# The up projection's tile pairs as seven block products of 132 token columns in place of eight

## The edit

For pairs 2 to 21 of each layer, the chunk's weights are seen as a 2x2 block matrix: the even and the odd blocks of 128 inputs against the gate and the value features. The tokens are seen as two halves of 132 columns. Gate and value of both halves are made by Strassen's method in Winograd's form: seven block products, each of four products over 128 inputs with 132 columns, in place of eight. Four sums of weight blocks (128 x 512 elements each) are made for each pair, two by GpSimd and two by VectorE, into two alternating buffers; the four sums of token blocks are made once a layer. The seven products lie in three of VectorE's banks: three, two and two. VectorE adds them together into GV, which holds gate and value of the pair in SBUF; ScalarE copies one product out first, and also computes the newest tap of the convolution with its bias, which VectorE did before. The old taps of the samples are multiplied once a layer by GpSimd. The last transposes of the gate columns wait for the last sum and the last tap.

```diff
+PLAIN_UP = 2
+PAIRS = KD // 2
+HT = NT // 2
...
+        GV = zf[:, 0:4 * (2 + 3 * HT)].rearrange("p (b r t) -> p b r t", b=2, r=2)
+        first_product = zf[:, 1592:1592 + HT]
+        old_taps = zf[:, 1724:1724 + NB * KF].rearrange("p (s f) -> p s f", s=NB)
+        old_taps1 = zf[:, 1900:1900 + NB * KF].rearrange("p (s f) -> p s f", s=NB)
+        WS = vpf[:, 0:4096].rearrange("p (b j k n) -> p b j k n", b=2, j=4, k=PAIRS)
...
+        XS = sgf[:, 0:4 * PAIRS * HT].rearrange("p (j k t) -> p j k t", j=4, k=PAIRS)
...
+        def up_weights(L, f):
+
+            m = L * NCH + UP_AT[L] + f
+            w = ring[:, m % SLOTS, 0:KD * 256].rearrange("p (k j n) -> p j k n", k=KD, j=2)
+            return {(i + 1, j + 1): w[:, i, j:KD:2, :] for i in range(2) for j in range(2)}
+
+        def x_quarter(x, j, n):
+
+            return x[:, j - 1:KD:2, HT * (n - 1):HT * n]
...
+                    def weight_sums(f):
+
+                        m = L * NCH + UP_AT[L] + f
+                        pool.wait_ge(weights_in[m % SLOTS], slot_count(m))
+                        pool.wait_ge(weights_used, SLOTS + m)
+                        w, out = up_weights(L, f), WS[:, f % 2]
+                        pool.tensor_tensor(out[:, 2], w[1, 1], w[2, 1], ALU.subtract).then_inc(w_diff_ready, 1)
+                        pool.tensor_tensor(out[:, 0], w[2, 1], w[2, 2], ALU.add).then_inc(w_sum_ready, 1)
+
+                    await_(act_freed, act_jobs(L, "conv", 1))
+                    await_(rows_out, L * 80 + 80)
+                    await_(cmp_out, L * 16 + 16)
+                    tap = [cvT[:, 16 + j, :].unsqueeze(1).broadcast_to([P, NB, KF]) for j in range(2)]
+                    pool.tensor_tensor(old_taps, cvT[:, 0:16:2, :], tap[0], ALU.mult)
+                    link(pool.tensor_tensor(old_taps1, cvT[:, 1:16:2, :], tap[1], ALU.mult))
+                    pool.tensor_tensor(old_taps, old_taps, old_taps1, ALU.add).then_inc(old_ready, 1)
+                    await_(normed, L * 3 * KD + 2 * KD)
+                    pool.tensor_tensor(XS[:, 2], x_quarter(xn, 2, 2), x_quarter(xn, 1, 2), ALU.subtract).then_inc(x_diff_ready, 1)
+                    for f in range(PLAIN_UP, KF):
+                        weight_sums(f)
...
-                for f in range(KF):
+                for f in range(PLAIN_UP):
...
-                pe.wait_ge(act_freed, act_jobs(L, "up", KF))
+                def product(region, lhs, rhs):
+
+                    for k in range(PAIRS):
+                        last = mm(region, lhs[:, k, :], rhs[:, k, :], k, PAIRS)
+                    return last
+
+                for f in range(PLAIN_UP, KF):
+                    next_chunk()
+                    w, s = up_weights(L, f), WS[:, f % 2]
+                    done = L * (KF - PLAIN_UP) + f - PLAIN_UP + 1
+                    bank = dve_bank()
+                    product(bank[:, 0:HT], w[1, 1], x_quarter(xn, 1, 1))
+                    product(bank[:, HT:2 * HT], w[1, 2], x_quarter(xn, 2, 1))
+                    if f == PLAIN_UP:
+                        pe.wait_ge(x_sums_ready, L + 1)
+                    pe.wait_ge(w_second_ready, done)
+                    product(bank[:, 2 * HT:3 * HT], s[:, 1], XS[:, 1]).then_inc(dve_ready, 1)
+                    bank = dve_bank()
+                    pe.wait_ge(w_sum_ready, done)
+                    product(bank[:, 0:HT], s[:, 0], XS[:, 0])
+                    pe.wait_ge(w_diff_ready, done)
+                    if f == PLAIN_UP:
+                        pe.wait_ge(x_diff_ready, L + 1)
+                    product(bank[:, HT:2 * HT], s[:, 2], XS[:, 2]).then_inc(dve_ready, 1)
+                    bank = dve_bank()
+                    pe.wait_ge(w_fourth_ready, done)
+                    product(bank[:, 0:HT], s[:, 3], x_quarter(xn, 2, 2))
+                    product(bank[:, HT:2 * HT], w[2, 2], XS[:, 3]).then_inc(dve_ready, 1)
+
+                pe.wait_ge(tapped, L * KF + KF)
+                pe.wait_ge(gate_summed, L * SUMMED + SUMMED)
...
-                            pe.wait_ge(dve_freed, dve_jobs(L, "up", kk + 1)) if o == 0 else None
+                            pe.wait_ge(gated_done, L * KF + kk + 1) if o == 0 else None
...
+                def newest_tap(f):
+
+                    fn(cv[:, f % 2, :], GV[:, f % 2, 0, 2:2 + NT], ACT.Identity, scale=cvT[:, 18, f:f + 1], bias=cvT[:, 19, f:f + 1]).then_inc(tapped, 1)
+
+                act_.wait_ge(rows_out, L * 80 + 80)
+                act_.wait_ge(cmp_out, L * 16 + 16)
+                for f in range(PLAIN_UP):
                     bank = take(base)
-                    if f >= 2:
-                        act_.wait_ge(conved, L * KF + f - 1)
-                    fn(GX[:, f % 2, 2:2 + NT], bank[:, 0:NT]).then_inc(gate_copied, 1)
+                    fn(GV[:, f, 0, 2:2 + NT], bank[:, 0:NT]).then_inc(gate_copied, 1)
                     fn(gcol[:, :, f], bank[:, SEQ - 2:NT]).then_inc(act_freed, 1)
                     if f == 0:
                         std(L, 1)
-                    if f >= 1:
-                        gelu(f - 1)
+                act_.wait_ge(gate_summed, L * SUMMED + 1)
+                newest_tap(0)
+                act_.wait_ge(gate_copied, L * 2 + 2)
+                newest_tap(1)
+                gelu(0)
+                for f in range(PLAIN_UP, KF):
+                    act_.wait_ge(dve_ready, up_bank(L, f, 0))
+                    fn(first_product, bankV[(V_AT[L]["up"] + PLAIN_UP + 3 * (f - PLAIN_UP)) % BANKS][:, 0:HT]).then_inc(first_copied, 1)
+                    gelu(f - 1)
+                    act_.wait_ge(gate_summed, L * SUMMED + f)
+                    fn(gcol[:, :, f], GV[:, f % 2, 0, SEQ:2 + NT])
+                    newest_tap(f)
...
+                dve.memset(GV[:, :, 0, 0:2], 0.0)
+                x = {(j, n): x_quarter(xn, j, n) for j in (1, 2) for n in (1, 2)}
+                dve.wait_ge(normed, L * 3 * KD + 2 * KD)
+                link(tt(XS[:, 0], x[1, 2], x[1, 1], SUB))
+                link(tt(XS[:, 1], x[2, 2], XS[:, 0], SUB))
+                tt(XS[:, 3], x[2, 1], XS[:, 1], SUB).then_inc(x_sums_ready, 1)
+
+                def more_weight_sums(f):
+
+                    m = L * NCH + UP_AT[L] + f
+                    done = L * (KF - PLAIN_UP) + f - PLAIN_UP + 1
+                    w, out = up_weights(L, f), WS[:, f % 2]
+                    dve.wait_ge(weights_in[m % SLOTS], slot_count(m))
+                    dve.wait_ge(w_diff_ready, done)
+                    tt(out[:, 1], w[2, 2], out[:, 2], SUB).then_inc(w_second_ready, 1)
+                    dve.wait_ge(w_second_ready, done)
+                    tt(out[:, 3], w[1, 2], out[:, 1], SUB).then_inc(w_fourth_ready, 1)
 
                 def conv(f):
-                    dve.wait_ge(gate_copied, L * KF + f + 1)
-                    if f == 0:
-
-                        dve.wait_ge(act_freed, act_jobs(L, "up", 1))
-                        tt(GX[:, 0, 2:2 + NT], GX[:, 0, 2:2 + NT], rstd[:], MUL)
-                        link(tt(gcol[:, :, 0], gcol[:, :, 0], rstd[:, SEQ - 2:NT], MUL))
-                    if f >= 2:
-                        dve.wait_ge(ff_gelu, L * KF + f - 1)
-                    x, c = GX[:, f % 2, :], cv[:, f % 2, :]
-                    tap = [cvT[:, 16 + j, f:f + 1] for j in range(4)]
-                    old = cvT[:, 0:16, f].rearrange("p (s j) -> p s j", j=2)
-                    link(ts(c, x[:, 2:2 + NT], tap[2], tap[3], MUL, ADD))
-                    stt(c[:, 0:SEQ], x[:, 1:1 + SEQ], tap[1], c[:, 0:SEQ], MUL, ADD)
-                    link(stt(c[:, SEQ:NT], old[:, :, 1], tap[1], c[:, SEQ:NT], MUL, ADD))
+
+                    dve.wait_ge(tapped, L * KF + f + 1)
+                    x, c = GV[:, f % 2, 0, :], cv[:, f % 2, :]
+                    tap = [cvT[:, 16 + j, f:f + 1] for j in range(2)]
+                    link(stt(c[:, 0:SEQ], x[:, 1:1 + SEQ], tap[1], c[:, 0:SEQ], MUL, ADD))
                     stt(c[:, 0:SEQ], x[:, 0:SEQ], tap[0], c[:, 0:SEQ], MUL, ADD)
-                    stt(c[:, SEQ:NT], old[:, :, 0], tap[0], c[:, SEQ:NT], MUL, ADD).then_inc(conved, 1)
+                    tt(c[:, SEQ:NT], old_taps[:, :, f], c[:, SEQ:NT], ADD).then_inc(conved, 1)
 
                 def gated(f):
+                    dve.wait_ge(ff_gelu, L * KF + f + 1)
+                    if f < PLAIN_UP:
+                        bank = take(base)
+                        if f == 0:
+                            link(tt(tg[:, 0, :], tg[:, 0, :], rstd[:], MUL))
+                        tt(act[:, f, :], tg[:, f % 2, :], bank[:, 0:NT], MUL).then_inc(dve_freed, 1)
+                        dve.wait_ge(dve_freed, base + n[0])
+                        dve.sem_inc(gated_done, 1)
+                    else:
+                        tt(act[:, f, :], tg[:, f % 2, :], GV[:, f % 2, 1, 2 + HT:2 + 3 * HT], MUL).then_inc(gated_done, 1)
+
+                dve.wait_ge(gate_copied, L * 2 + 1)
+                dve.wait_ge(act_freed, act_jobs(L, "up", 1))
```

(97 more changed lines are left out.)

## The program it belongs to

```python
D_MODEL, D_FF = 1024, 2816
...
    up = rmsnorm(h, g_ffn) @ w_up
    gp, val = jnp.split(up, 2, axis=-1)
    ext = jnp.concatenate([conv_prefix.astype(gp.dtype), gp], axis=1)
    conv = conv_b
    for j in range(CONV_W):
        conv = conv + conv_w[j] * ext[:, j:j + T]
    h = h + (jax.nn.gelu(conv) * val) @ w_down
```

## Baseline

| | |
|---|---|
| time, median of three runs | 1131.0 us (1128.04 to 1136.82) |
| span of the profiled execution, which is its own time | 1135.0 us |
| TensorE products (PE) busy | 1101.8 us, 97% |
| TensorE weight loads (PEld) busy | 910.0 us, 80% |
| VectorE (DVE) busy | 476.3 us, 42% |
| ScalarE (ACT) busy | 288.9 us, 25% |
| GpSimd (POOL) busy | 167.9 us, 15% |
| moved by DMA | 162.27 MB, 143 GB/s |
| share of the chain that ended last | PE 86%, DVE 8%, ACT 2% |

### Profiler output for the unedited kernel

One profiled execution on the slowest core, in us unless ns is written; L12 is line 12 of the kernel. 1 busy time (PEld: TensorE's weight loads), 2 busy tenths in 40 slices (PEclk: granted clock), 3 DMA queues, 4 the chain that ended last, 5 costly groups with the idle time before them and its releaser, 6 DMA issues.

```text
span 1135.0 us, 16873 instructions
## 1 busy us (share of the span) xinstructions
PE 1101.8 (97%) x6495; PEld 910.0 (80%) x6495; DVE 476.3 (42%) x1201; ACT 288.9 (25%) x931; POOL 167.9 (15%) x290
## 2 busy tenths in 40 slices
PE   7999999999999999999999999999999999999996
PEld 5888776688888888888888778767888888888885
DVE  5999616523422222242435863472334222210032
ACT  4446334401211111110344462352112111100021
POOL 4763601003000000106003623000000000010000
PEclk9999998999999999999999999999999999999998
DMA  9654853146555553444555368323355555444441
GB/s 245 188 146 105 251 166 92 61 147 161 148 148 149 148 148 102 134 138 150 185 158 149 112 173 275 69 93 101 125 148 146 149 148 148 126 128 143 130 145 39
DMA packets 240833, 162.27 MB, mean 143 GB/s; under 512 B 25708, under 2 KB 234848, under 8 KB 240674
## 3 DMA queue, kind: packets, MB, share of 16 engines
q1 hardware_dynamic: 230946, 145.50, 44.6%
q0 software_dynamic: 5056, 13.50, 4.0%
q10 hardware_dynamic: 4752, 2.20, 0.8%
HBM read 157.94 MB, written 7.58 MB: 146 GB/s over the span
## 4 chain that ended last, share of the span: by engine, by line
PE 86%; DVE 8%; ACT 2%; issue 2%; DMA 1%; SPq 1%; DVEq 0%; ACTq 0%
PE bank_act L705 40%; PE bank_dve L705 37%; DVE kT L1827 1%; PE bank_dve L1021 1%; PE bank_act L1096 1%; PE bank_o L1111 1%; DVE pcw L1834 1%; DVE Sf L1816 1%; PE bank_o L1063 1%; DVE vpast L1830 1%; DVE vpast L1824 1%; DVE Sf L1831 1%; DMA R<-in_x_prompt_dram 1%; PE bank_act L895 1%; PE bank_o L1107 0%
## 5 line engine op out<-in xcount | busy, mean ns | idle before, releaser
L705 PE MATMUL bank_act<-xn,ring 128*128 128x264 f32 x1568 | 368.8, 392 | 2.7 <-DVE xn L1791 1.8
L705 PEld LDWEIGHTS bank_act<-xn,ring 128*128 128x128 f32 x1568 | 300.1, 193 | 60.3 <-issue 6.3
L705 PE MATMUL bank_dve<-R,ring 128*128 128x264 f32 x704 | 157.6, 386 | 0.0
L705 PE MATMUL bank_dve<-xn,ring 128*128 128x264 f32 x672 | 156.4, 386 | 0.0
L705 PEld LDWEIGHTS bank_dve<-R,ring 128*128 128x128 f32 x704 | 133.4, 190 | 22.5
L705 PEld LDWEIGHTS bank_dve<-xn,ring 128*128 128x128 f32 x672 | 127.7, 190 | 21.8
L2011 DVE TENSOR_SCALAR PT<-GX,PT 128x264 f32<-128x264 f32 x44 | 18.4, 417 | 200.5 <-ACT GX L1254 200.4
L1254 ACT ACTIVATE GX<-bank_act 128x264 f32<-128x264 f32 x44 | 17.2, 391 | 269.0 <-PE bank_act L705 269.0
L654 POOL DMA_DIRECT2D out_dram<-kall x2 | 1.1, 548 | 445.4 <-ACT kall L1254 445.4
L1254 ACT ACTIVATE xn<-hT 128x264 f32<-128x264 f32 x32 | 13.6, 423 | 202.7 <-DVE hT L2030 150.5
L1254 ACT ACTIVATE PT<-bank_act 128x10 f32<-128x10 f32 (+4 forms) x94 | 29.5, 314 | 127.8 <-PE bank_act L705 123.8
(11 more groups left out here) (373 smaller groups left out, 1358.9 us busy)
## 6 DMA issues: line engine op xcount, KB each, us to landing
ring<-in_w_up_dram SPq DMA_DIRECT2D x88, 512.0 KB, 5.1
ring<-in_w_in_dram SPq DMA_DIRECT2D x28, 1024.0 KB, 6.0
ring<-in_w_down_dram SPq DMA_DIRECT2D x32, 704.0 KB, 4.6
ring<-in_w_glu_dram SPq DMA_DIRECT2D x16, 512.0 KB, 4.4
ring<-in_w_o_dram SPq DMA_DIRECT2D x8, 1024.0 KB, 5.1
ring<-in_w_ple_gate_dram SPq DMA_DIRECT2D x8, 1024.0 KB, 5.2
PT<-in_cache_cmp_dram SPq DMA_DIRECT2D x64, 64.0 KB, 2.6
ring<-in_w_a_dram SPq DMA_DIRECT2D x8, 512.0 KB, 7.0
```

Source lines behind the costliest of these rows:

```text
L705: ins = pe.matmul(out, lhsT, rhs, start=(k == 0), stop=(k == nk - 1))
```

## Forecast, written ahead of the run

TensorE was taken to bound the kernel where the change acts: 1131 us before, minus 33 for fewer columns, plus 6 for starts and ends of two layers, gives 1104 us, range 1095 to 1124.

## Timing with the edit

The kernel now needs 1.5% less time.

The kernel now takes 1114.7 us (median of 4 runs, 1112.93 to 1116.2) against 1132.4 us before (4 runs): a ratio of 0.985, interval 0.982 to 0.988, 17.7 us less. That is inside the forecast range of 1095 to 1124 us, 10.7 us above the forecast itself. The size of the gain depends on the runs of the kernel before: over the nine of them made by the end of the experiments (1127.6 to 1139.2 us) their median is 1128.3, and against that the gain is 13.6 us, a ratio of 0.988.

The account below looks back on a forecast made before the run.

Parts of the forecast that it names:

- TensorE stays the bound, and weight loads hide behind 132 columns: Up projection: 56 passes of about 112 ns, 6.3 us a tile pair, 0.82 us saved, times 40: 33 us.
- The rival, that each of the 56 loads would cost the 141 ns: Up projection: sustained loads not hidden, 7.9 us a pair, about 1168 us; slower by over 1% was given 0.10.
- VectorE and GpSimd fit beside it in the steady pairs: Tile pairs: VectorE 4.6 us, with waits about 5 of 6.3; GpSimd about 3 us; added work mostly off the path.
- The end of the stage: Each layer's end: gate column transposes wait for the last addition, a copy and a tap, 1.3 us.
- The start of each layer: Token sums, weight sums and two convolutions come before the first value bank is free: 1 to 2 us.
- the sum: Whole kernel: 33 us saved by fewer columns, less 6 us for starts and ends of two layers.
- VectorE and GpSimd slowing each other: Milder rival, tile pairs: VectorE exceeds 6.3 us, giving back 10 to 20 us; no chance of its own stated.

## Afterwards

### Why the prediction was right, and which term was mis-sized

**TensorE stays the bound, and weight loads hide behind 132 columns: right.** A pair in the middle of the stage, of 56 passes of 132 columns in place of 32 of 264, was forecast at 6.3 us at 112 ns a pass. It measured 6.30 us, 112.5 ns a pass, against 7.12 us before (222.5 ns a pass of 264 columns); 20 pairs in each of two layers give 32.8 us, as forecast. The rival, that each of the 56 loads would cost the 141 ns it is recorded with, did not come about: recorded load times overlap. A half-width pass costs 112.5 and not 111.25 ns, so a small part of a pass does not shrink with its columns. The Trainium skill, TensorE: Matmul & The Clock Gate, section "Wait — 56ns, not 53.3ns?", gives each matmul a fixed 2.5 ns beside its columns; the trace agrees, since 264 columns took 222.5 ns and 132 took 112.5, which leaves 2.5 ns at zero columns.

**VectorE and GpSimd fit beside it in the steady pairs: right.** VectorE was expected to be busy 4.6 us a pair and was 4.1 (73.55 us in 18 pairs), GpSimd 2.6 us where 3 was expected. There the order of the work keeps them mostly apart: GpSimd waits for TensorE and starts at 390.24 us, just as the second of VectorE's two weight sums ends, and these took 0.68 and 0.69 us.

**The end of the stage: right.** The transposes of the gate columns, which now wait for the last sum and the last tap, were forecast to lose 1.3 us in each layer. The recorded wait is 1.32 us, and by the pace of the passes the loss is 1.5.

**The start of each layer was mis-sized, and this is the 10 us by which the forecast missed.** The term stood for the token sums, weight sums and convolutions that VectorE does before the first value bank is free, and was put at 1 to 2 us. The start costs 6.9 us in the first layer and 6.7 in the second: in the first, pair 2 takes 13.2 us instead of 6.3 (until pair 3 starts at 320.40 us). The account of the first layer is 20 x 0.82 = 16.4 us from fewer columns, less 6.9 at the start and 1.5 at the end: 8.0 us, against 8.03 measured; of the second, less 6.7 and 1.5, 8.2 against 8.23. Both layers together give 16.3 us, where the sum had 27. The prediction gave no working for the 1 to 2 us. It did name the mechanism, VectorE and GpSimd slowing each other, and a price of 10 to 20 us, but as a rival and for VectorE's load in the steady pairs; it came about at the start of each layer, where the forecast had put nothing for it.

**The cause of that loss is that GpSimd's sums hold up VectorE's.** At the start of the stage both engines work on SBUF operands at once, and five of VectorE's instructions took 1.70, 1.65, 1.50, 1.27 and 1.64 us. With GpSimd's sums there cut to 4 elements and VectorE's work untouched, they took 0.73, 0.71, 0.43, 0.17 and 0.69 us, 5.0 us less; TensorE's 3.24 us wait for the bank of pair 0 was gone, and the kernel took 1101.0 us, 13.7 us less than the change; so without GpSimd's sums VectorE's work there costs TensorE nothing. With GpSimd's weight sums of pairs 2 and 3 only moved ahead of the norm, nothing left out, it took 1103.4 us. With VectorE's own token sums cut to 4 elements instead, it took 1111.8 us, and the tiny sums were still recorded at 1.17 and 1.20 us: taking work from VectorE helps little, since the next instruction waits for GpSimd in its place. So the other explanation, that VectorE simply has too much to do there, fell.

The Trainium skill, SBUF — State Buffer, section "Who interferes with whom", says that a VectorE instruction with two SBUF inputs contends with a GpSimd instruction that reads SBUF, and that whoever starts first keeps the shared ports for its whole instruction. The traces agree with it: of VectorE's two-input sums, those that began at 302.31 and 308.96 us, just before GpSimd's at 302.35 and 308.97, took their undisturbed 0.71 and 0.68 us, and the one that began at 303.05, with GpSimd's already running, took 1.70 us and ended only after GpSimd's was over. The same section of the Trainium skill extends this to VectorE instructions with one SBUF input in a two-port mode, which tensor_scalar can enter. With GpSimd's weight sums moved ahead of the norm, a tensor_scalar took 1.04 us beside them and 0.36 without, which fits.

**The wait cost more than its own length.** During the 3.24 us wait for the bank the granted clock fell from 1.00 to 0.50, the 1.2 GHz level, and stayed there until about 319.5 us; the 24 passes from 314.16 to 319.50 took 5.34 us where 2.70 is usual, 2.6 us more. The clock did not fall in the two kernels that run the same short passes without the wait (1.00 from 307.2 to 320 us with GpSimd's first sums small, from 309.3 to 320 with them moved), so the short passes are not what lowers it here. In the stage it fell after waits of 2.46 us (VectorE's token sums small) and 3.24 us, in both layers, and not after waits of 1.0 us (for the norm) and 1.3 us (for the tap). That the wait itself lowers the clock is thus borne out by which kernels show it; no run varied the idle time alone. The length of a wait does not decide it either. In the profile before, the clock was 0.50 from 118.6 to 121.3 us, after a wait of 1.36 us; at the same place in the profile after, a wait of 1.09 us was followed by 1.00. And with GpSimd's first sums small it fell to 0.50 near 702 us, where no wait in the 40 us before was over 0.3 us.

### What to carry to other kernels

Fewer columns in more, shorter float32 passes pays by the columns as long as 132 of them cover a weight load, and the distance of pass starts in a dense stream tells this beforehand, not the recorded duration of a load. When work is spread over VectorE and GpSimd, price each stretch where both read SBUF as if they took turns, above all at a stage's start, where neither has slack; then move GpSimd's part to where VectorE is idle. A wait of TensorE of some microseconds can cost more than its length. Here 3.85 us of idle time (0.61 and 3.24) brought 2.6 us more at half clock, and 2.46 us brought 1.6 more, 1.6 to 1.7 times the wait in all; these are two cases, and shorter waits went either way.

### What the runs showed of the hardware that was not expected

With VectorE's token sums cut down, a sum of 4 elements was recorded at 1.17 to 1.20 us while GpSimd was summing, against 0.16 us alone: the recorded duration contains the time it is held up. In a run of back-to-back sums the two engines alternate, one instruction each, so five VectorE instructions lost 5.0 us to GpSimd instructions of about 1.3 us. GpSimd's own are held up less, 1.72 to 1.83 us instead of 1.27. The granted clock of TensorE also fell where TensorE had hardly waited: in the profile before it was 0.50 from 170 to 172 us, after no wait over 0.3 us in the 20 us before, and the cause of that stays open.
